# Order of attention and convolution work in an encoder layer: conv pieces next to the scores, values for two steps at a time, q weights in halves

**Profile.** How to read it: one execution, slowest core, us unless ns; L and a number is a source line. 1 busy time by engine, 2 the same in 40 slices (tenths; PEclk the granted TensorE clock), 3 DMA queues, 4 the chain that set the end, 5 groups by cost and what they waited for, 6 DMA issues and landing times.

```text
span 1350.5 us, 27581 instructions; the slowest of 8 cores (1344.0 to 1350.5 us)
## 1 busy us (share of the span) xinstructions
PE 1278.8 (95%) x9704; PEld 721.9 (53%) x9704; DVE 594.1 (44%) x1621; ACT 534.8 (40%) x1439; POOL 319.5 (24%) x434
## 2 busy tenths in 40 slices
PE   1599999999999999999999899999999999999997
PEld 1365555555654565565445655555655456666443
DVE  0354676567226322223473466665822632222125
ACT  1444776545216411113352377764621641111013
POOL 1103444410336100001221155441023610000121
PEclk9999999999999999999999999999999999999999
DMA  9917544578651533864528354547433163444223
GB/s 164 214 42 144 114 97 95 111 203 158 125 94 33 94 67 72 155 150 104 126 109 158 74 115 102 109 94 204 89 63 64 32 125 63 74 81 88 44 59 125
DMA packets 36403, 143.07 MB, mean 106 GB/s; under 512 B 7401, under 2 KB 9449, under 8 KB 26533
## 3 DMA queue, kind: packets, MB, share of 16 engines
q0 software_dynamic: 12432, 83.65, 35.1%
q1 hardware_dynamic: 23837, 57.67, 15.0%
HBM read 193.56 MB, written 11.40 MB: 152 GB/s over the span
## 4 chain that ended last, share of the span: by engine, by line
PE 84%; DMA 4%; DVE 4%; ACT 3%; issue 3%; POOL 2%; DVEq 0%; ACTq 0%; POOLq 0%
PE psum_all L791 24%; PE psum_all L738 18%; PE psum_all L809 11%; PE psum_all L630 9%; PE psum_all L491 5%; PE psum_all L649 5%; DMA wsl<-wg 4%; PE psum_all L576 3%; PE psum_all L760 2%; PE psum_all L592 2%; DVE hT L1238 2%; PE psum_all L561 1%; PE psum_all L498 1%; ACT arena L849 1%; POOL arena L1785 1%
## 5 line engine op out<-in xcount | busy, mean ns | idle before, releaser
L791 PE MATMUL psum_all<-hT,wsl 128*128 128x384 bf16 x2112 | 345.4, 326 | 3.1 <-ACT hT L859 1.5
L791 PEld LDWEIGHTS psum_all<-hT,wsl 128*128 128x128 bf16 x2112 | 205.8, 98 | 140.8 <-issue 6.0
L1576 DVE TENSOR_TENSOR arena<-psum_all,arena 128x384 bf16<-128x384 f32 x132 | 73.4, 558 | 257.0 <-PE psum_all L791 245.6
L809 PE MATMUL psum_all<-wsl,arena 128*128 128x512 bf16 x792 | 172.9, 379 | 0.0
L1093 ACT ACTIVATE arena<-psum_all 128x384 bf16<-128x384 f32 x132 | 64.5, 494 | 259.1 <-PE psum_all L791 256.0
L1732 POOL TENSOR_TENSOR arena<-arena 128x384 bf16<-128x384 f32 (+2 forms) x152 | 123.1, 831 | 145.6 <-DVE arena L1353 145.6
L301 POOL DMA_DIRECT2D wsl<-wg x68 | 38.2, 562 | 495.8 <-PE psum_all L791 238.9
L938 ACT ACTIVATE arena<-arena 128x193 f32<-128x193 f32 x288 | 127.6, 445 | 69.3 <-DVE arena L1346 69.2
L630 PE MATMUL psum_all<-hT,wsl 128*128 128x416 bf16 (+2 forms) x768 | 145.7, 336 | 0.0
L738 PE MATMUL psum_all<-hT,wsl 128*128 128x384 bf16 x768 | 140.5, 326 | 2.8 <-ACT arena L1026 2.2
L738 PE MATMUL psum_all<-arena,wsl 128*128 128x384 bf16 x768 | 140.5, 325 | 0.0
(11 more groups left out here) (131 smaller groups left out, 1319.7 us busy)
## 6 DMA issues: line engine op xcount, KB each, us to landing
wsl<-wg POOLq DMA_DIRECT2D x68, 1024.0 KB, 10.4
arena<-xp SPq DMA_DIRECT2D x34, 512.0 KB, 10.9
wsl<-wd POOLq DMA_DIRECT2D x8, 1408.0 KB, 10.4
yp<-arena SPq DMA_DIRECT2D x16, 512.0 KB, 2.6
arena<-arena SPq DMA_DIRECT2D x64, 78.2 KB, 2.2
arena<-arena SPq DMA_DIRECT2D x64, 78.2 KB, 2.1
arena<-arena SPq DMA_DIRECT2D x64, 78.1 KB, 2.2
arena<-arena SPq DMA_DIRECT2D x64, 78.1 KB, 3.0
```

The costliest lines, as they stand in the source:

```text
L791: m = nc.tensor.matmul(ps[:, 0:384], lhsT=v[:, kc, c0:c0 + 128], rhs=self.hT[:, kc, n0:n1], start=(kc == 0), stop=(kc == 7))
L809: m = nc.tensor.matmul(bank[t][:, :], lhsT=self.actT[:, 11 * kh + kc, 128 * t:128 * t + 128], rhs=v[:, kc, :], start=(kh == 0 and kc == 0) ...
L1576: i = nc.vector.tensor_tensor(out=self.actT[:, 2 * gi + fc, n0:n1], in0=self.bank(key)[:, 0:384], in1=self.sgs[turn % 2], op=ALU.mult)
```

**Old kernel.**

- Three timed runs: 1351.78, 1446.39 and 1564.85 us
- Profiled execution, time: 1352.03 us
- Profiled execution, span of its cores: 1344.0 to 1350.5 us
- TensorE busy: 1278.8 us, 95% of the span
- VectorE, ScalarE, GpSimd busy: 594.1, 534.8, 319.5 us
- TensorE busy in 0 to 50 us: 10.09 us, DMA engines 96% busy
- TensorE busy in 150 to 200 and 200 to 250 us (attention of the first pass): 50.00 and 49.82 us
- VectorE busy in the same two stretches: 34.81 and 34.38 us
- TensorE busy in 800 to 850 and 850 to 900 us (attention of the second pass): 50.00 and 49.65 us

**Reference program.**

```python
h = rmsnorm(x, norm1_g) * (1 + sc1) + sh1          # mod = silu(c) @ w_ada + b_ada
proj = h @ w_in                                    # q 1024 | k 256 | v 256 | glu 2048 | gates 2048
s = q @ k.T / 8 + rel_bias                         # own chunk of 64 frames and the 128 before it
m = max(s.max(), sink)
p = exp(s - m); p = p / (p.sum() + exp(sink - m))
att = p @ v                                        # 16 q heads, 4 kv heads, head_dim 64
a, g = split(glu)
z = concat([prev, a * sigmoid(g)])
y = depthwise_conv(z, dw_w)  + dw_b                # width 31, causal
y_b = silu(layernorm(y)) @ w_conv_out
m = (sigmoid(g_a) * (att @ w_attn_out) + sigmoid(g_b) * y_b) @ w_out
x = x + gt1 * m
x = x + gt2 * swiglu(rmsnorm(x) * (1 + sc2) + sh2) # up to 2 x 2816 columns, down to 1024
y = rmsnorm(x, final_g)
```

**Change tried.** The values of two successive steps (the same tile and head pair, b = 0 and 1) are computed together, one step later than before for the first of them: four matmuls of 512 columns in place of eight of 256, right behind the scores. The transposed probabilities of both steps lie in one buffer of four parts. The list of pieces is placed by whole steps: GLU and "z" pieces go to the first or second place of a turn, the convolution's "y" pieces always to the end of the second place, ahead of the next turn's scores; blocks 1 and 2 of "y" form one run. The first load of q weights comes in two halves, with the matrix's halves laid out one behind the other. The first two sets of convolution weights are built by VectorE during the projections in place of the start of the attention stage. ScalarE gets a one-column exponent at the end of its projection work.

The diff, without the declaration of the one-column buffer and the general form of the host's layout helper:

```diff
@@ -231,7 +232,8 @@
         self.kcb = cut(30720, [2, 256], BF16)
         self.scb = [cut(31744 + 3088 * i, [4, BAND], F32) for i in range(3)]
         self.pnb = [cut(41008 + 2048 * i, [4, 256], BF16) for i in range(3)]
-        self.PTs = [cut(47152 + 2048 * i, [2, 4, 128], BF16) for i in range(2)]
+
+        self.PTs = cut(47152, [2 * 2, 4, 128], BF16)
         self.smst = cut(51248, [3, 12], F32)
 
         self.zc = [cut(51408 + 2 * ZW * i, [ZW], BF16) for i in range(3)]
@@ -284,6 +286,18 @@
         self.pe.wait_ge(self.sig(f"w_landed{n % 3}"), n)
         return self.wsl[n % 3][:, 0:kc * cols].rearrange("p (k c) -> p k c", k=kc)
 
+    def q_weight(self, s, i):
+
+
+        if i >= 4:
+            return self.weight(s, "q1"), (i - 4) * 128
+        if s == 0 and i < 2:
+            self.pe.wait_ge(self.sig("q0_landed"), 0)
+        else:
+            self.weight(s, "q0")
+        w = self.wsl[self.w_index[(s, "q0")] % 3]
+        return w[:, 2048 * (i // 2):2048 * (i // 2) + 2048].rearrange("p (k c) -> p k c", k=8), (i % 2) * 128
+
     def slot_used(self, s, name, signal, key):
 
         self.slot_last[self.w_index[(s, name)]] = (signal, key)
@@ -298,6 +312,10 @@
             out, src = self.wsl[n % 3][:, :], self.wd[int(name[2:])]
         else:
             out, src = self.wsl[n % 3][:, 0:4096], self.wg[SHARED_GROUPS.index(name)]
+        if (s, name) == (0, "q0"):
+            first = self.sig("q0_landed")
+            self.nc.gpsimd.dma_start(out=out[:, 0:2048], in_=src[:, 0:2048]).then_inc(first.sem, first.count(0, 16))
+            out, src = out[:, 2048:4096], src[:, 2048:4096]
         self.nc.gpsimd.dma_start(out=out, in_=src).then_inc(landed.sem, landed.count(n, 16))
 
     def load_after(self, s, name):
@@ -349,9 +367,10 @@
             order = x(1, 2, 3) + n(1, 2, 3) + x(0)
             order += q(0, 0) + n(0) + x(4) + q(1, 0) + x(5) + n(4) + k(0) + x(6) + n(5) + v(0, 1) + x(7) + n(6) + v(2, 3) + n(7)
             order += q(0, 1) + x(8) + q(1, 1) + x(9) + n(8) + k(1) + n(9) + [("constants", 0, 0)] + v(4, 5, 6, 7)
-            order += q(0, 2) + q(1, 2) + k(2) + v(8, 9)
+            order += q(0, 2) + q(1, 2) + [("taps", 0, 0)] + k(2) + [("taps", 1, 0)] + v(8, 9)
         else:
-            order = [i for h in range(2) for bi in range(3) for i in q(h, bi)] + [i for bi in range(3) for i in k(bi)] + v(*range(NT))
+            order = [i for h in range(2) for bi in range(3) for i in q(h, bi)] + [i for bi in range(3) for i in k(bi)]
+            order += v(0, 1, 2, 3) + [("taps", 0, 0)] + v(4, 5, 6) + [("taps", 1, 0)] + v(7, 8, 9)
         return order + [("kn", t, 0) for t in self.new_key_tiles(s)]
 
     def conv_blocks(self):
@@ -361,27 +380,30 @@
     def pieces_between(self, s):
 
 
+
         order = []
-        y = lambda c: [(("y", c, bi), 8 * (512, 512, 160)[bi]) for bi in range(3)]
+        y = lambda c: [([("y", c, 0)], 512), ([("y", c, 1), ("y", c, 2)], 672)]
         for c in range(8):
             if c == 7:
                 order += y(5)
             for bi in range(3):
                 width = NB_Z[bi][1] - NB_Z[bi][0]
-                order += [(("g", c, bi), width * 8), (("a", c, bi), width * 8)]
+                order += [([("g", c, bi)], width), ([("a", c, bi)], width)]
             if c >= 1:
-                order += [(("z", c - 1, 0), 512)]
+                order += [([("z", c - 1, 0)], 64)]
             if 2 <= c < 7:
                 order += y(c - 2)
-        order += [(("z", 7, 0), 512)] + y(6)
-        halves = 2 * (len(self.attention_steps()) + 3)
+        order += [([("z", 7, 0)], 64)] + y(6)
+        steps = len(self.attention_steps()) + 3
         total = sum(cost for _, cost in order)
-        out = [[] for _ in range(halves)]
+        out = [[] for _ in range(2 * steps)]
         spent = 0
-        for piece, cost in order:
-            out[min(halves - 1, int(spent * halves / total))].append(piece)
+        for run, cost in order:
+            at = (spent + cost / 2) * steps / total
+            n = int(at)
+            out[2 * n + (1 if run[0][0] == "y" or at - n >= 0.5 else 0)] += run
             spent += cost
-        return out
+        return [sorted(pieces, key=lambda piece: piece[0] == "y") for pieces in out]
 
     def out_order(self):
 
@@ -503,10 +525,10 @@
             key = (kind, s, i, bi)
             if kind == "n":
                 self.pe_norm1_tile(s, i)
-            elif kind in ("x", "constants"):
+            elif kind in ("x", "constants", "taps"):
                 pass
             elif kind == "q":
-                wide(key, self.weight(s, f"q{i // 4}"), (i % 4) * 128, *NB_Q[bi], self.sig(other(i + bi) + "_proj"))
+                wide(key, *self.q_weight(s, i), *NB_Q[bi], self.sig(other(i + bi) + "_proj"))
                 if bi == 2 and i % 4 == 3:
                     self.slot_used(s, f"q{i // 4}", done, key)
             elif kind == "k":
@@ -577,25 +599,24 @@
             m.then_inc(done.sem, done.count(("pt", s, n)))
 
         def values(n):
-            t, j, b = steps[n]
-            pe.wait_ge(self.sig("dve_attn"), ("pt", s, n))
-            if b == 0:
-                self.claim(3, ("o", s, t, j), self.sig("act_attn"))
-            pts = self.PTs[n % 2]
-            out = self.banks[3].rearrange("p (e b x) -> p e b x", e=2, b=2)
+
+            t, j, _ = steps[n]
+            pe.wait_ge(self.sig("dve_attn"), ("pt", s, n + 1))
+            ps = self.claim(3, ("o", s, t, j), self.sig("act_attn"))
+            out = ps.rearrange("p (b e x) -> p b e x", b=2, e=2)
             for half in range(2):
                 for h in range(2):
                     d = slice(64 * (2 * j + h), 64 * (2 * j + h) + 64)
                     p = slice(64 * h, 64 * h + 64)
-                    rhs = pts[:, half, 2 * h:2 * h + 2, :]
+                    rhs = self.PTs[:, half::2, 2 * h:2 * h + 2, :]
                     if half == 1 or t < 9:
-                        m = nc.tensor.matmul(out[p, :, b, :], lhsT=self.Vt[:, t if t == 9 else t - 1 + half, d], rhs=rhs,
-                                             start=(half == 0 and b == 0), stop=(half == 1), tile_position=(0, 64 * h), skip_group_check=True)
+                        m = nc.tensor.matmul(out[p, :, :, :], lhsT=self.Vt[:, t if t == 9 else t - 1 + half, d], rhs=rhs,
+                                             start=(half == 0), stop=(half == 1), tile_position=(0, 64 * h), skip_group_check=True)
                     else:
                         for e in range(2):
-                            m = nc.tensor.matmul(out[p, e, b, :], lhsT=self.Vc[:, e, d], rhs=rhs[:, e], start=(e == 0 and b == 0), stop=False,
+                            m = nc.tensor.matmul(out[p, :, e, :], lhsT=self.Vc[:, e, d], rhs=rhs[:, :, e, :], start=(e == 0), stop=False,
                                                  tile_position=(0, 64 * h), skip_group_check=True)
-            m.then_inc(done.sem, done.count(("o", s, n)))
+            m.then_inc(done.sem, done.count(("o", s, t, j)))
 
         for n in range(ns + 3):
             if n == 0:
@@ -608,10 +629,10 @@
                 pe.wait_ge(self.sig("d_Vc"), (s, 1))
             if n < ns:
                 scores(n)
+            if n >= 4 and n % 2 == 0:
+                values(n - 4)
             for piece in pieces[2 * n] if n else []:
                 self.pe_piece(s, *piece)
-            if n >= 3:
-                values(n - 3)
             if 2 <= n < ns + 2:
                 transposes(n - 2)
             for piece in pieces[2 * n + 1]:
@@ -914,6 +935,8 @@
             elif kind == "v" and other(i) == "act" and i not in self.new_key_tiles(s):
                 act.wait_ge(mm, key)
                 self.act_copy(self.Vt[:, i, :], self.bank(key)[:, 0:256], done, key)
+
+        self.nc.scalar.activation(out=self.unused[:, :], in_=self.epsT[:, :], func=AF.Exp)
         act.wait_ge(mm, ("kc", s, 0))
         if s == 1:
             for n in range(2):
@@ -940,18 +963,17 @@
             i.then_inc(done.sem, done.count(("e", s, n)))
 
         def output(n):
-            t, j, b = steps[n]
-            if b == 1:
-                act.wait_ge(self.sig("pe_attn"), ("o", s, n))
-                out = self.attT[:, 2 * j:2 * j + 2, 4 * (t - 1):4 * t, :].rearrange("p b (e u) q -> p b e (u q)", e=2)
-                self.act_copy(out, self.bank(("o", s, t, j)).rearrange("p (e b x) -> p b e x", e=2, b=2), done, ("o", s, t, j))
+            t, j, _ = steps[n]
+            act.wait_ge(self.sig("pe_attn"), ("o", s, t, j))
+            out = self.attT[:, 2 * j:2 * j + 2, 4 * (t - 1):4 * t, :].rearrange("p b (e u) q -> p b e (u q)", e=2)
+            self.act_copy(out, self.bank(("o", s, t, j)).rearrange("p (b e x) -> p b e x", b=2, e=2), done, ("o", s, t, j))
 
         self.act_turn = 0
         for n in range(ns + 3):
             if n < ns:
                 exponent(n)
-            if n >= 3:
-                output(n - 3)
+            if n >= 4 and n % 2 == 0:
```

(17 more changed lines are left out.)

**Outcome.** New time over old: 0.9975, so close to no change.

The changed kernel takes 1349.28 us (median of 11 runs) against 1353.57 us before. The ratio, which leaves out the runs of over 1370 us (four before, two after), is 0.9975, 95% interval 0.9966 to 0.9984. By this ratio the change is 3.4 us faster, with 2.2 to 4.6 us inside the interval. The prediction said 10 us.

What follows compares the result with a forecast made beforehand. TensorE, busy for 95% of the span, was taken to bound the stretch that the change touches. The terms 6 + 4 + 2 + 1 - 3 = 10 us came off 1351.8 us, giving 1342 us, range 1326 to 1354.

Steps and rivals of the forecast that it cites:

- merged values: In attention, 36 values groups in place of 72 carry the 0.12 us overhead less often: 4.3 to 8.6 us saved, 6 taken.
- fewer changes of array shape: In attention, scores lie 0.10 us above their stream; convolution pieces beside them could save 7 us over 72 steps, 4 taken.
- early convolution weights: Convolution taps built early take away at most 1.2 us of TensorE waits; 1 us of gain taken.
- q weights in halves: First-pass projections: two of four chunks start early, 2.7 us out of 9.5 us waiting for weights; 2 us gain taken.
- new waits: In attention, values directly behind scores wait 0.4 us for a PSUM copy where no piece lies between; 3 us loss taken.
- the worst case: In attention, all 36 merged groups wait, 14 us, transposes wait for normalised scores, regrouping saves next to nothing: 1362 us.

**Why the prediction was wrong.**

The forecast of 10 us was the sum of 10 us of TensorE time to be saved in the attention stages (6 for merged values, 4 for fewer changes of array shape), 1 us of waits that early convolution weights were to take away, 2 us for q weights in halves, and 3 us against it for new waits. Measured were 3.4 us (2.2 to 4.6). TensorE's saving came, and more. Two other terms failed, and they are the main cause of the small gain: the new waits, which kept the attention stages to 4.2 us less where 8 were forecast, and the q weights in halves, with which the projections became 2.4 us longer where 2 us were to be gained.

**TensorE time in attention: right in size, partly wrong in mechanism.** Stage length less waits fell from 143.7 and 143.2 us to 138.3 and 136.0 us, 12.6 us where 10 were forecast; about 1.5 us of it are a stretch at half speed that the forecast did not see (below). With values step by step again the occupied time grew by 5.3 us (forecast 6 for the merging), and with the old placing of pieces by 3.7 us (forecast 4). The forecast took the two for separate things, an overhead of 0.12 us within each values group and one of 0.10 us within each scores group. The traces show one thing behind most of both: about 0.1 us is lost at each change of array shape, at the end of the group ahead of it, and such changes fell from 163 to 113 in the first pass's stage and from 155 to 105 in the second's. The forecast doubted its 4 us because a GLU piece behind transposes, without any change of shape ahead of it, also took 1.82 us. But scores followed that piece, so its time holds a change: with transposes behind it, the same 512 columns take 1.74 us.

**New waits: the mis-sized term, 3 us forecast and 8.4 measured.** TensorE gave up 12.6 us of work in the two stages and waited 8.4 us longer, so that they became 4.2 us shorter together. The 3 us were meant for values that follow the scores and wait for VectorE's copy, at 0.4 us each (a copy of 0.65 us less 0.27 us of scores). On the slowest core there were six such waits of 0.5 us on average, about as forecast, and two of 1.1 us in the sample tile; they alone came to 5.0 us. When the merged values went back behind the first pieces of their turn, waits fell by 5.1 us, work rose by 2.2, and the stages took 3.0 us less. The other waits come from the placing, to which the sum had given no wait at all, only the worst case named it: it takes 3.7 us of TensorE time away and adds 4.4 us of waits, 3.0 of them of transposes for the normalised scores where a place ahead of them is empty. With the old placing and everything else changed the stages took 0.9 us less. Thus the placing's forecast of 4 us came true as work and was worth nothing as time.

**The q weights in halves: 2 us forecast as a gain, a loss of about 2 us instead.** The step that failed is the one that counted 2.7 us of matmuls, started early, as time taken off the wait for weights, and took the stream of loads to be as long as before. TensorE did start 2.4 us earlier (45.2 us against 47.6), but the projections ended at 110.0 us in place of 107.6. With the load whole again in the changed kernel they ended at 106.6 us, with halves by partitions, which are two loads with rows of full length, at 106.7, and with quarters at 114.3. So it is the shorter row, not the second load, that hands the transfer engines to the token loads beside it (on core 2 these land 38.9 us after their issue, with full rows 42.7). The first q load then takes 9.8 to 10.2 us from the landing of the load ahead of it to its own, where it takes 8.0 to 8.3 with full rows, and the load behind it, the second set of q weights, lands that much later: TensorE waits for it (4.19 us on core 2) and then runs the next matmuls at a lower granted clock (0.50 in the first 2.5 us), 6.89 us in place of 5.36. Counted from the landing of the load ahead, the projections end after 70.0 to 71.3 us in the four kernels with halves and after 68.6 to 68.9 in the three with full rows, so the loss is 1.1 to 2.7 us.

The early start could not have brought 2 us even with full rows. In the kernel before, that second set came into use 0.5 us after it had landed (median of the cores), so a first set that is done sooner would only have waited for it. The 9.5 us of waiting that the 2 us were taken from are also those of one core, the slowest; on the other seven at most 6.7 us are put down to the weights.

**Early convolution weights: 1 us forecast, more measured in the second pass, by another way.** The 1 us stood for a wait of the scores that the profile puts down to VectorE's reciprocals, 1.2 us in all on the slowest core. That wait did not go, it rose to 2.2 us on the slowest core after. What went is another: VectorE's 2.35 us for two of these builds stood ahead of its first work on the scores, and the 0.87 us that TensorE waited for that work in the second pass are gone. What the forecast did not see is a stretch of half speed behind that wait and two more (1.06 and 1.51 us). In the kernel before, core 2, two stretches of the second pass (us from and to, length, busy us of TensorE, of its weight loads, of VectorE, ScalarE and GpSimd, then the granted clock, the DMA share and GB/s), and in the changed kernel:

```profile
760.00:765.00 5.00, 2.44 (x19) 1.08 (x17) 2.04 (x11) 3.15 (x12) 1.61 (x2) 1.00 0.12 31
765.00:770.00 5.00, 5.00 (x33) 3.07 (x30) 3.64 (x20) 2.20 (x10) 1.61 (x2) 0.66 0.01 3
```

```profile
760.00:765.00 5.00, 3.49 (x22) 1.45 (x19) 2.85 (x17) 3.58 (x16) 1.43 (x2) 1.00 0.71 154
765.00:770.00 5.00, 5.00 (x47) 3.37 (x46) 3.96 (x19) 4.21 (x18) 2.96 (x5) 1.00 0.01 3
```

TensorE was busy for 2.44 of 5 us before, and then the mean granted clock was 0.66: part of that stretch ran at 1.2 and not 2.4 GHz. In the changed kernel it was busy for 3.49 of the 5 us, and the clock stayed at 1.00. Sixteen matmuls of 256 columns took 3.28 us in the slow stretch and 1.85 elsewhere, 1.4 us more, on all eight cores (2.8 to 3.5 us). None of the kernels with early convolution weights shows it, with old placing or new, with merged values or single ones. In the first pass only two cores had it before, and there their stage took 148.2 and 148.3 us where the other six took 146.4 to 146.8, which prices it at about 1.5 us. It is a part of why the second pass gained 4.1 us and the first 0.1; the larger part is that the waits grew by 3.1 us in the second pass and by 5.3 in the first. That the early weights removed the slow stretch fits these runs, but they were not undone alone.

**What stays open.** The stage medians add up to about 1 us, less than the timed gain of 3.4 (they come from one execution each). The first gated stage went from 144.6 to 145.6 us with single cores at 148; it lies between 144.3 and 145.6 in all kernels measured, from waits for weights, which no run ties to a part of the change.

**What to carry to other kernels.**

Where one engine is busy all the time, price a reordering in two columns: the work it takes from that engine, and the waits it creates where a group moves closer to what it depends on; here the first was 12.6 us and the second 8.4. Cut a load for an early start only where the next load has landed well before it is needed; here it landed 0.5 us before. If other transfers run beside it, cut it so that the rows stay as long: with rows of half the length the part that was wanted first came earlier, and everything behind it about 2 us later. After such a change look at every later load of the stream, not only at the one that was cut.

**What the runs showed of the hardware.**

- A change of array shape cost about 0.1 us at the end of the group ahead of it: from the whole array to a part, 1.74 to 1.82 us and 1.41 to 1.50 us for GLU pieces and 0.45 to 0.55 us for transposes; from 32-column parts to scores, 1.74 to 1.85 us, and to the whole array, 0.56 to 0.67 us. For changes away from scores (64 rows) and values (64 columns) no run has a group without a change to compare with.
- A transfer with rows cut in two or four lost against another queue although the bytes stayed the same: with 1840, 1968 and 2256 packets in the weights' queue the token loads landed 42.7, 38.9 and 37.5 us after issue, and the load that was cut took 8.3, 9.9 and 15.5 us from the landing of the one ahead of it.
- Matmuls of 512 columns in pairs on the two column halves take 0.56 us for 4, those of 256 columns 0.35 us: twice the columns in 1.6 times the time. The 0.21 us between them are 0.41 ns a column (512 more in each half), the pace of a GLU piece (1.74 us for 4,096), so by this estimate about 0.14 us per group do not depend on its length.
